# One opening stage rearranged: modulation on two engines, scores in groups, the first block routed group by group, 64 candidate pairs

## The chip, the core and the metric

The kernel runs on one core of a Trainium2 chip. The metric is the device time of one execution in microseconds; times quoted from a trace come from one profiled execution.

## The reference

A trunk of two layers over 512 tokens of width 1024, all in float32. Layer 0 mixes tokens with gated linear attention (4 heads, chunked, with a cumulative log gate), layer 1 with a forgetting attention of 16 heads. Ahead of every sub-layer stands a norm with shift and scale from a conditioning vector c, and each sub-layer's result is scaled by a gate from c: these 112 columns of 128 numbers are the *modulation*, `c @ mod_w + mod_b`, and need 112 tiles of 128x1024 weights. Every layer ends with a product-key expert retrieval, which dominates the time:

```python
q = (xb @ w_q).reshape(TB, PH, 2, PEER_DQ // 2)          # 8 heads, 2 halves of 128
s = jnp.einsum('thpd,hpnd->thpn', q, sub_keys)           # 128 keys per half
s_half, i_half = lax.top_k(s, K)                         # K = 16
cand = (s_half[:, :, 0, :, None] + s_half[:, :, 1, None, :]).reshape(TB, PH, K * K)
top_s, top_c = lax.top_k(cand, K)
i0 = jnp.take_along_axis(i_half[:, :, 0], top_c // K, axis=-1)
i1 = jnp.take_along_axis(i_half[:, :, 1], top_c % K, axis=-1)
idx = i0 * NK + i1                                        # 8 x 16 = 128 experts per token
a = gelu(einsum('td,thkd->thk', xb, u_tab[idx]))
out = einsum('thk,thkd->td', softmax(top_s) * a, v_tab[idx])
```

## The kernel before, in words

Tokens go in halves of 256 (`HALF`), each of two blocks of 128 (`TBH`). PLAN orders the stages: ("gla",0,0) and ("route",0,0) with no window of gathers; then four windows, the first three with the mixing and the routing of the next half beside them, the last with gathers alone. A window is 256 steps of two gathers each (512 gathers of 128 rows x 4 KB): U rows, of which VectorE forms dot products with the token (`dots_of`, line 858), and V rows, which TensorE mixes into PSUM (`mix_rows`, line 336). Both go through `ring`, 12 slots of 512 KB; GpSimd issues them (line 1550), each when its slot is used up. The interleaving of steps with stage work is fixed in the program: TensorE's `weave` and `fill_gap`, VectorE's `work` with a credit in us for each step, and `position`, which tells the other engines how far TensorE had come. `open_block` lets the first block's 64 steps start early, within the stage with no window.

The opening stage. SyncE issues x, the row c, constants, modulation tiles, `col` (biases and small columns), weight tiles (`wring`, 4 slots; tile j is issued when tile j-3 has started) and, between them by MODS_AFTER, more modulation tiles into 8 slots of the ring. VectorE multiplies a tile by c and sums it in one operation (`mods`, line 793), 64 of the 112. The other 48 go through 4 slots: GpSimd multiplies (line 1563), ScalarE sums (line 1307) and issues the next transfer. Their places in each engine's program are written by hand: VectorE's 6, 10, 2, 6, 12, 4, 4, 8 x 1 and 12.

`gla`: norm (`adaln`), projections q, k, g, v of one weight tile each (line 422, 16 matmuls), the gate, then eight levels of a doubling scheme: VectorE makes a difference (line 988) and its negative magnitude (992), ScalarE the exponential (1384), VectorE g_ql (998) and GpSimd g_kl (1585), TensorE multiplies them (486), VectorE keeps the masked part (981). Then inter-block products (510), head norm (1406, 530, 539), gain (1054) and output projections with a residual (833). `route`: norm, 16 query projections, four tiles of keys (570) for scores of the first and again of the second block; for each block VectorE finds the 16 largest of 128 sixteen times (`top16`), adds all 256 pairs for each of 8 heads, finds the 16 largest of them, splits the place into two names with a one-hot of 128x2048 for each side, and writes the indices and the softmax gate. ScalarE copies the second block's scores only after VectorE has left the first's (`s_free`). The first gather waits for `route_ready`, after the gate.

## Time and profile before

| | us |
|---|---|
| median of 3 runs (3442.32 to 3444.39) | 3442.72 |
| the profiled execution | 3442.35 |
| its span | 3440.2 |
| TensorE, VectorE, GpSimd busy | 2175.2, 2065.7, 2162.0 |
| first gather issued | 398.46 |
| bytes moved by DMA | 1257.64 MB |

Busy times are sums over the span; a matmul's end is modelled. In the table of stretches a share near 1 of the 16 DMA engines means that transfers run at full speed. In a timeline row the first two numbers are start and length, and the brackets hold how long the engine stood idle before and what ended that.

### The profile page before, as it was taken

The page shows a single profiled execution, that of the slowest core. Times are in us where ns is not written, and L with a number is a line of the kernel's source. Part 1 is how long each engine was busy: PE and PEld are TensorE (multiplying, and loading weights), DVE is VectorE, ACT ScalarE, POOL GpSimd, SP SyncE. Part 2 cuts the span into 40 slices and gives each one's busy share as a digit, 9 for nine tenths or more (in the row PEclk, how much of TensorE's full clock was granted, in tenths as well). Part 3 has the DMA queues.
Part 4 walks back from the last instruction along what each step waited for, and adds up shares of the span by engine and source line. Part 5 has one row for each costly group of instructions (what it writes and reads, how often), then busy time and mean ns, then how long its engine had stood idle before and what let it go on. Part 6 is the DMA issues. An engine that isn't in the chain of part 4 may idle for free. (4 is left out here: it accounts for less than half of the span.)

```text
span 3440.2 us, 29515 instructions
## 1 busy us (share of the span) xinstructions
PE 2175.2 (63%) x10056; PEld 1189.3 (35%) x10056; DVE 2065.7 (60%) x4390; ACT 403.1 (12%) x753; POOL 2162.0 (63%) x2117
## 2 busy tenths in 40 slices
PE   4858002687756788698837787799774730471077
PEld 3847001445641166334621176333561100110011
DVE  6863999614979177604889077512779459308900
ACT  2234001101100031211100021111110000000000
POOL 2564246676647765577557755367566777777775
PEclk8979555899879998698879998599787975796599
DMA  8657379899999999999999999689999999999999
GB/s 339 230 189 294 138 249 382 336 416 385 375 415 356 395 383 419 349 419 419 406 382 347 412 382 419 252 350 395 355 412 329 391 419 420 420 420 420 420 419 366
DMA packets 347310, 1257.64 MB, mean 366 GB/s; under 512 B 38416, under 2 KB 40592, under 8 KB 347168
## 3 DMA queue, kind: packets, MB, share of 16 engines
q0 software_dynamic: 294912, 1073.87, 78.7%
q1 hardware_dynamic: 45920, 158.87, 11.8%
q10 hardware_dynamic: 6336, 23.07, 1.9%
q8 instruction: 81, 1.33, 0.1%
q14 instruction: 61, 0.50, 0.0%
HBM read 1253.56 MB, written 2.10 MB: 365 GB/s over the span
## 5 line engine op out<-in xcount | busy, mean ns | idle before, releaser
L1550 POOL DMA_INDIRECT ring<-in_u,idx x1024 | 967.3, 945 | 665.0 <-DVE dots L858 425.4
L858 DVE CUSTOM_DVE_ANT_0 ring<-ring,h_now 128x1024 f32<-128x1024 f32 x976 | 1160.3, 1217 | 295.2 <-DMA ring<-in_u,idx 287.5
L1550 POOL DMA_INDIRECT ring<-in_v,idx_by_k x1024 | 1011.5, 988 | 408.0 <-issue 248.2
L336 PE MATMUL acc<-ring,spread 128*32 128x512 f32 x4096 | 934.0, 611 | 505.1 <-DMA ring<-in_v,idx_by_k 502.3
L336 PEld LDWEIGHTS acc<-ring,spread 128*32 128x32 f32 x4096 | 218.1, 110 | 1124.2 <-issue 1113.0
L422 PE MATMUL bank<-hT,wring 128*128 128x256 f32 x2048 | 461.1, 388 | 12.4 <-ACT tmp L1353 12.4
L422 PEld LDWEIGHTS bank<-hT,wring 128*128 128x128 f32 x2048 | 396.5, 195 | 79.7 <-issue 23.7
L1181 DVE TENSOR_REDUCE f_nm<-bank 128x1 f32<-128x128 f32 (+3 forms) x64 | 31.3, 491 | 324.9 <-PE bank L652 324.8
L1563 POOL TENSOR_TENSOR ring<-ring,htok 128x1024 f32<-128x1024 f32 x48 | 133.4, 2793 | 125.3 <-DMA ring<-in_mt 125.2
L858 DVE CUSTOM_DVE_ANT_0 ring<-ring,htok 128x1024 f32<-128x1024 f32 x48 | 57.4, 1226 | 248.5 <-DMA ring<-in_u,idx 248.1
L1353 ACT ACTIVATE tmp<-bank 128x256 f32<-128x256 f32 (+3 forms) x212 | 90.5, 436 | 507.6 <-PE bank L422 364.0
L793 DVE CUSTOM_DVE_ANT_0 ring<-ring,htok 128x1024 f32<-128x1024 f32 x64 | 105.8, 1682 | 69.0 <-DMA ring<-in_mt 68.5
L350 PE MATMUL h_now<-const,acts 128*128 128x128 f32 x8 | 3.5, 444 | 222.2 <-DVE acts L865 222.2
L422 PE MATMUL bank<-tmp,wring 128*128 128x256 f32 x512 | 115.3, 386 | 9.6 <-DVEq L1209 6.9
L878 DVE SCALAR_TENSOR_TENSOR xT<-h_now,mod,xT 128x128 f32<-128x128 f32 x64 | 17.2, 341 | 167.1 <-PE h_now L370 167.1
L358 PE MATMUL bank<-const,idxf 128*128 128x128 f32 x8 | 2.1, 320 | 174.6 <-DVE idxf L1123 122.7
L440 PE MATMUL bank<-hT,const 128*128 128x256 f32 x128 | 44.1, 519 | 103.8 <-DVEq L928 51.2
L422 PEld LDWEIGHTS bank<-tmp,wring 128*128 128x128 f32 x512 | 98.4, 194 | 26.4 <-DVEq L1209 7.6
L981 DVE COPY_PREDICATED tmp<-levmask,bank 128x512 f32<-128x512 uint8 x32 | 22.7, 732 | 132.5 <-PE bank L486 132.3
L858 DVE DVE_READ_ACCUMULATOR2_ANT dots<- 128x1 f32 x1024 | 84.1, 82 | 0.0
L1585 POOL TENSOR_TENSOR tmp<-tmp 128x1024 f32<-128x1024 f32 x16 | 46.4, 2900 | 58.9 <-ACT tmp L1384 48.3
L350 PEld LDWEIGHTS h_now<-const,acts 128*128 128x128 f32 x8 | 1.5, 188 | 226.4 <-DVE acts L865 225.6
(159 smaller groups left out, 2214.3 us busy)
## 6 DMA issues: line engine op xcount, KB each, us to landing
wring<-in_wt SPq DMA_DIRECT2D x224, 512.0 KB, 6.6
ring<-in_mt SPq DMA_DIRECT2D x68, 512.0 KB, 9.0
ring<-in_mt ACTq DMA_DIRECT2D x44, 512.0 KB, 5.1
ring<-in_u,idx POOLq DMA_INDIRECT x1024, 10.9
ring<-in_v,idx_by_k POOLq DMA_INDIRECT x1024, 7.5
xT<-in_xt SPq DMA_DIRECT2D x1, 2048.0 KB, 8.3
out_xt<-xT SPq DMA_DIRECT2D x2, 1024.0 KB, 10.1
htok<-in_crow SPq DMA_DIRECT2D x1, 512.0 KB, 9.1
```

Of the source, the lines that this page charges most:

```text
L336: mm = pe.matmul(acc[g * QUAD:(g + 1) * QUAD, c], spread[:, g, t * QUAD:(t + 1) * QUAD], ring[:, slot_of(s, i), 512 * c:512 * (c + 1)], st ...
L422: mm = pe.matmul(b[:, 0:HALF], w[:, c], src[:, c], start=c == 0, stop=c == DC - 1)
L440: mm = pe.matmul(b[:, 0:HALF], ones, hT[:, c], start=c == 0, stop=c == DC - 1)
L793: dve.tensor_tensor_reduce(w, w, c_row, 1.0, 0.0, ALU.mult, ALU.add, mod[:, j:j + 1])\
L858: dve.tensor_tensor_reduce(u, u, h, 1.0, 0.0, ALU.mult, ALU.add, dots[:, b % 2, k:k + 1]).then_inc(sem["dot_ready"], 1)
L878: ins = dve.scalar_tensor_tensor(x, bank_of(name)[:, i * P:(i + 1) * P], mod[:, 48 * l + 40 + c:48 * l + 41 + c], x, ALU.mult, ALU.add)
L981: freed(dve.copy_predicated(g_attn[:, tb], m, bank_of(name)[:].rearrange("p (a b) -> p a b", a=GLA_H)), name)
L1181: dve.tensor_reduce(f_nm[:, u % 2:u % 2 + 1], bank_of(name)[:, 0:keys], AX_X, ALU.max, negate=True)\
L1353: freed(act.activation(dst, src(b) if src else b, ACT.Copy, scale=scale), name)
L1550: pool.indirect_dma_start(ring[:, slot_of(s, i)], None, table, bass.IndirectOffsetOnAxis(ap=rows, axis=0))\
L1563: pool.tensor_tensor(ring[:, slot], ring[:, slot], c_row, ALU.mult).then_inc(sem["mod_scaled"], 1)
L1585: pool.tensor_tensor(g_kl, g_k, e3, ALU.mult).then_inc(sem["kl_ready"], 1)
```

## The change

All modulation tiles leave GpSimd and ScalarE: VectorE does 76 (12 ring slots, from SyncE, counts by hand 6, 10, 6, 3, 8, 7 x 1, 6, 8 x 2 and 14) and TensorE the last 36, as columns of one PSUM bank, right after the first half's scores; c stands in `col` for that, so TensorE waits for `col` at its start. `col` and the small weights are issued after 12 modulation tiles. GpSimd keeps gathers alone, and g_kl goes to VectorE. Queries and scores come in four groups of four lists, for both blocks with one load of the keys; both blocks have score buffers of their own, `s_free` goes. The first block is routed group by group while TensorE makes the next, the other blocks in one piece once both have all scores. Of 256 pairs only 64 are formed, which hold the 16 largest, and their place is decoded with 14 small operations. Gathers wait for the indices and no longer for the gate.

```diff
+NCAND = 64
+GROUP = 4
...
-DVE_SLOTS, POOL_SLOTS = 8, 4
-BY_POOL = 48
-MODS_DVE = [*range(40), *range(40 + BY_POOL, NMOD)]
-MODS_POOL = [*range(40, 40 + BY_POOL)]
-
-MODS_AFTER = {5: (24, 25), 6: (26, 27), 7: (28, 29), 8: (30, 31), **{9 + i: (32 + i,) for i in range(4)},
-              **{14 + i: (36 + i,) for i in range(8)}, **{24 + i: (44 + i,) for i in range(8)},
...
+MODS_DVE = NMOD - 36
+
+MODS_AFTER = {4: (28, 29), 5: (30, 31), 6: (32, 33), 8: (34, 35), 9: (36, 37), 10: (38, 39), 11: (40, 41), 12: (42, 43),
+              **{13 + 2 * i: (44 + i,) for i in range(6)}, 25: (50, 51, 52, 53, 54, 55, 56),
+              **{28 + i: (57 + 2 * i, 58 + 2 * i) for i in range(8)}, 38: (73, 74, 75)}
...
-                for j in range(HP):
-                    project(TILES[f"pq{l}"] + j, f"pq{r}.{j}", hT)
-                fill_gap(1)
-                taken(pe, f"pq{r}.{HP - 1}")
...
+                for g in range(HP // GROUP):
+                    mine = range(GROUP * g, GROUP * (g + 1))
+                    for j in mine:
+                        project(TILES[f"pq{l}"] + j, f"pq{r}.{j}", hT)
+                    fill_gap(1)
+                    taken(pe, f"pq{r}.{mine[-1]}")
+                    w, _ = tile(TILES[f"keys{l}"] + GROUP * g // DC)
+                    for tb in range(TBH):
+                        name = f"s{r}.{tb}.{g}"
+                        b = bank(name, tb)
+                        for i, j in enumerate(mine):
+                            mm = pe.matmul(b[:, i * P:(i + 1) * P], r_q[:, j, tb * P:(tb + 1) * P], w[:, j % DC],
+                                           start=True, stop=True)
+                            if i == 0 and tb == 0:
+                                mm.then_inc(sem["tile_started"], 1)
+                        done(mm, name)
                 if r == 0:
-
-
+                    mods()
                     open_block()
                     fill_gap(48)
+
+            def mods():
+
+                b = bank("mod_pe", 3)
+                for i in range(NMOD - MODS_DVE):
+                    w, _ = tile(TILES["mod_pe"] + i)
+                    for c in range(DC):
+                        mm = pe.matmul(b[:, i:i + 1], w[:, c], col[:, COL_C + c:COL_C + c + 1], start=c == 0, stop=c == DC - 1)
+                        if c == 0:
+                            mm.then_inc(sem["tile_started"], 1)
+                done(mm, "mod_pe")
...
+            pe.wait_ge(sem["col_loaded"], 16)
...
-            for d in range(DVE_SLOTS):
+            for d in range(NSLOT):
                 mods(d)
             sp.dma_start(col[:], cols).then_inc(sem["col_loaded"], 16)
-            for d in range(DVE_SLOTS, 2 * DVE_SLOTS):
+            sp.dma_start(wsmall[:].rearrange("p a c n -> p (a c n)"), small).then_inc(sem["small_loaded"], 16)
+            sp.dma_start(wg2[:], wgate).then_inc(sem["small_loaded"], 16)
+            for d in range(NSLOT, 16):
                 mods(d)
             for j in range(WR):
                 weights(j)
             sp.dma_start(view(tmp, 7168, 8 * P), masks).then_inc(sem["mask_loaded"], 16)
-            sp.dma_start(wsmall[:].rearrange("p a c n -> p (a c n)"), small).then_inc(sem["small_loaded"], 16)
-            sp.dma_start(wg2[:], wgate).then_inc(sem["small_loaded"], 16)
-            for i in range(POOL_SLOTS):
-                sp.dma_start(ring[:, DVE_SLOTS + i], mt[MODS_POOL[i]]).then_inc(m_ready[DVE_SLOTS + i], 16)
-            for d in range(2 * DVE_SLOTS, 3 * DVE_SLOTS):
+            for d in range(16, 28):
...
+                    full(dve, "mod_pe")
+                    freed(dve.tensor_copy(mod[:, MODS_DVE:], bank_of("mod_pe")[:, 0:NMOD - MODS_DVE]), "mod_pe")
+                    taken(dve, "mod_pe")
...
-                    mods(2)
+                    mods(6)
...
-                    mods(12)
+                    mods(14)
...
-                    mods(6)
-                else:
-                    mod_batch(40, 72)
...
+                if g == 0:
+                    mods(3)
...
-                    mods(12)
+                    mods(8)
+                e3 = g_e.rearrange("p (a b) -> p a b", a=GLA_H)
...
-                    dve.tensor_tensor(g_ql, g_q, g_e.rearrange("p (a b) -> p a b", a=GLA_H), ALU.mult)\
-                       .then_inc(sem["ql_ready"], 1)
+                    dve.tensor_tensor(g_ql, g_q, e3, ALU.mult).then_inc(sem["ql_ready"], 1)
+                    dve.tensor_tensor(g_kl, g_k, e3, ALU.mult).then_inc(sem["kl_ready"], 1)
+                    if g == 0:
+                        mods(1)
...
+                dve.wait_ge(sem["last_exp"], g + 1)
+                dve.tensor_tensor(g_kl, g_k, e3, ALU.mult).then_inc(sem["kl_ready"], 1)
                 keep(7)
                 dve.drain().then_inc(sem["attn_ready"], 1)
                 if g == 0:
-                    mods(4)
                     mod_batch(16, 24)
-                    mods(4)
+                    mods(6)
                 dve.wait_ge(sem["chunk_exp"], g + 1)
...
+                             (lambda: mods(2)) if g == 0 else lambda: None)
...
-                    taken(dve, f"s{r}.{tb}.3")
...
+                    if (r, tb) == (0, 0):
+                        for g in range(HP // GROUP):
+                            taken(dve, f"s{r}.{tb}.{g}")
+                            route_heads(l, r, tb, GROUP // 2 * g, GROUP // 2 * (g + 1))
+                    else:
+                        for block in range(TBH):
+                            taken(dve, f"s{r}.{block}.{HP // GROUP - 1}")
+                        route_heads(l, r, tb, 0, PH)
+                    route_gate(r, tb)
+                    if (r, tb) == (0, 0):
+                        open_block()
+                if r == 0:
+                    mod_batch(40, 72)
+            def route_heads(l, r, tb, first, last):
+                z, heads, n = ROUTING[r, tb], slice(first, last), last - first
+                lists, choices = slice(2 * first, 2 * last), slice(TOPK * first, TOPK * last)
+                top16(z.v[:, lists], z.i[:, lists], r_s[tb][:, lists])
+                mark(dve.tensor_copy(z.names[:, lists], z.i[:, lists]))
+                both = z.v[:].rearrange("p (h s) k -> p h s k", s=2)[:, heads]
+                va, vb, cand = both[:, :, 0], both[:, :, 1], z.cand[:, heads]
+                for at, a0, na, nb in ((0, 0, 1, 16), (16, 1, 3, 8), (40, 4, 4, 4), (56, 8, 8, 1)):
+                    mark(dve.tensor_tensor(cand[:, :, at:at + na * nb].rearrange("p h (a b) -> p h a b", a=na),
+                                           va[:, :, a0:a0 + na].unsqueeze(3).to_broadcast([P, n, na, nb]),
+                                           vb[:, :, 0:nb].unsqueeze(2).to_broadcast([P, n, na, nb]), ALU.add))
+                settle()
+                top16(z.ts[:, heads], z.tc[:, heads], cand)
+                link(dve.tensor_copy(z.max[:, heads].unsqueeze(2), z.ts[:, heads, 0:1]))
+                shifted = dve.tensor_tensor(z.ts[:, heads], z.ts[:, heads], z.max[:, heads].unsqueeze(2)
+                                            .to_broadcast([P, n, TOPK]), ALU.subtract)
+                if last == PH:
+                    shifted.then_inc(sem["top_ready"], 1)
+                    told("top_ready", TBH * r + tb + 1)
+                else:
+                    mark(shifted)
+                tc = z.tc[:, heads].rearrange("p a b -> p (a b)")
+                u, w, a, b = [x[:, choices] for x in z.u], [x[:, choices] for x in z.w], z.a[:, choices], z.b[:, choices]
+                mark(dve.tensor_scalar(u[0], tc, 3, None, ALU.logical_shift_right))
+                mark(dve.tensor_scalar(u[1], tc, 2, None, ALU.logical_shift_right))
+                mark(dve.tensor_copy(b, tc))
+                settle()
+                for i in range(2):
+                    mark(dve.tensor_copy(w[i], u[i]))
+                settle()
+                link(dve.tensor_scalar(a, w[1], -6.0, 0.0, ALU.add, ALU.max))
+                link(dve.scalar_tensor_tensor(a, w[0], -1.0, a, ALU.add, ALU.max))
+                link(dve.scalar_tensor_tensor(a, b, -48.0, a, ALU.add, ALU.max))
+                mark(dve.tensor_scalar(w[0], a, 8.0, 8.0, ALU.mult, ALU.add))
+                mark(dve.tensor_scalar(w[1], a, 4.0, 24.0, ALU.mult, ALU.add))
+                settle()
+                link(dve.scalar_tensor_tensor(w[0], a, 16.0, w[0], ALU.mult, ALU.min))
+                link(dve.tensor_tensor(w[0], w[0], w[1], ALU.min))
+                link(dve.scalar_tensor_tensor(w[0], a, 48.0, w[0], ALU.add, ALU.min))
+                link(dve.tensor_tensor(b, b, w[0], ALU.subtract))
+                work(3.0 * n / PH)
+                for side, which in enumerate((a, b)):
+                    hot = z.hot[:, choices]
+                    link(dve.tensor_tensor(hot, which.unsqueeze(2).to_broadcast([P, n * TOPK, TOPK]),
+                                           iota.unsqueeze(1).to_broadcast([P, n * TOPK, TOPK]), ALU.is_equal))
+                    by_head = hot.rearrange("p (h k) a -> p h k a", h=n)
+                    names = z.names[:].rearrange("p (h s) k -> p h s k", s=2)[:, heads, side]
+                    link(dve.tensor_tensor(by_head, by_head, names.unsqueeze(2).to_broadcast([P, n, TOPK, TOPK]), ALU.mult))
+                    work(5.0 * n / PH)
+                    mark(dve.tensor_reduce(z.sel[:, side, choices], hot, AX_X, ALU.add))
+                    work(2.3 * n / PH)
                     settle()
+                link(dve.scalar_tensor_tensor(a, z.sel[:, 0, choices], float(NK), z.sel[:, 1, choices], ALU.mult, ALU.add))
+                by_block = dve.tensor_scalar(idx[:, r % 2, tb * NSEL + TOPK * first:tb * NSEL + TOPK * last], a,
+                                             float(l * EXPERTS), None, ALU.add)
+                for_turn = dve.tensor_scalar(idxf[:, tb, choices], a, float(l * EXPERTS), None, ALU.add)
+                if last == PH:
+                    by_block.then_inc(sem["idx_ready"], 1)
+                    for_turn.then_inc(sem["idxf_ready"], 1)
+                else:
+                    mark(by_block)
+                    mark(for_turn)
+            def route_gate(r, tb):
+                z = ROUTING[r, tb]
+                dve.wait_ge(sem["top_exp"], TBH * r + tb + 1)
+                link(dve.tensor_reduce(z.sum, z.ts, AX_X, ALU.add))
+                link(dve.reciprocal(z.sum, z.sum))
+                link(dve.tensor_tensor(gate[:, r % 2, tb * NSEL:(tb + 1) * NSEL].rearrange("p (h k) -> p h k", h=PH), z.ts,
+                                       z.sum.unsqueeze(2).to_broadcast([P, PH, TOPK]), ALU.mult))
...
-                        pool.wait_ge(sem["route_ready" if kind == "U" else "vidx_ready"], b + 1)
+                        pool.wait_ge(sem["idx_ready" if kind == "U" else "vidx_ready"], b + 1)
                     for i in range(PAIR):
                         n = PAIR * s + i
                         if n < NSLOT:
-                            pool.wait_ge(sem["mod_used" if n < DVE_SLOTS else "mod_summed"],
-                                         len(MODS_DVE) if n < DVE_SLOTS else BY_POOL)
+                            pool.wait_ge(sem["mod_used"], MODS_DVE)
...
```

## Rows read from the trace of the kernel before

**Rows 1.** the page's table of busy time over the whole span

```profile
PE 2175.2 (63%) x10056; PEld 1189.3 (35%) x10056; DVE 2065.7 (60%) x4390; ACT 403.1 (12%) x753; POOL 2162.0 (63%) x2117
```

**Rows 2.** the table of stretches of the span, all engines

```profile
core 0: us, PE busy (x) PEld busy (x) DVE busy (x) ACT busy (x) POOL busy (x), PEclk, DMA share, GB/s
0.00:398.50 398.50, 242.73 (x1256) 206.10 (x1256) 264.31 (x430) 117.44 (x197) 163.06 (x62) 0.81 0.62 230
398.50:574.00 175.50, 1.20 (x3) 0.67 (x4) 168.03 (x414) 5.21 (x7) 102.91 (x108) 0.50 0.85 312
...
1020.00:1140.00 120.00, 78.34 (x325) 19.96 (x327) 109.15 (x408) 5.59 (x10) 87.62 (x80) 0.89 0.95 354
...
2790.00:3440.00 650.00, 249.09 (x1048) 61.35 (x1046) 317.88 (x536) 6.87 (x11) 473.17 (x504) 0.75 1.01 413
```

**Rows 3.** the timeline of the first 50 us: start, length, instruction, idle time before

```profile
7.75 0.85 SPq L724 DMA_DIRECT2D col<-in_cols  x1
...
11.15 5.85 PE L440 MATMUL bank<-hT,const 128*128 128x256 f32 x16 [11.15 <-DMA const<-in_consts]
...
19.63 0.42 DVE L810 TENSOR_SCALAR rms<-bank 128x256 f32<-128x256 f32 x1
...
36.72 4.04 ACT L1344 ACTIVATE hT<-hT,mod 128x256 f32<-128x256 f32 x8 [16.17 <-DVE mod L804]
...
39.23 5.38 PE L453 MATMUL bank<-hT,wsmall 128*16 128x256 f32 x16 [22.24 <-DMA wg<-in_wgate]
```

**Rows 4.** the page's DMA issues: count, KB each, median us to landing

```profile
wring<-in_wt SPq DMA_DIRECT2D x224, 512.0 KB, 6.6
ring<-in_mt SPq DMA_DIRECT2D x68, 512.0 KB, 9.0
...
col<-in_cols SPq DMA_DIRECT2D x1, 60.5 KB, 13.4
```

**Rows 5.** the timeline, TensorE from the gate to the last level

```profile
69.69 26.31 PE L422 MATMUL bank<-hT,wring 128*128 128x256 f32 x112 [12.40 <-ACT tmp L1353]
...
108.77 3.75 PE L486 MATMUL bank<-tmp 128*128 128x128 f32 x16 [12.77 <-issue]
...
173.43 1.95 PE L486 MATMUL bank<-tmp 128*128 128x128 f32 x16
```

**Rows 6.** VectorE's line 988, lengths in ns (shortest/median/longest)

```profile
L988 DVE TENSOR_TENSOR tmp<-tmp x14: 1210/2293/3412, 101.6 to 777.1; 128x1024 f32<-128x1024 f32 x14
```

**Rows 7.** the timeline from the last level to the first gather

```profile
194.79 3.75 PE L510 MATMUL bank<-tmp,kvmem 128*128 128x128 f32 x16 [16.25 <-DVE tmp L1016]
...
212.67 1.89 ACT L1406 ACTIVATE tmp<-kvmem 128x2048 f32<-128x2048 f32 x1
...
228.87 5.45 DVE L1054 SCALAR_TENSOR_TENSOR kvmem<-kvmem,col 128x1024 f32<-128x1024 f32 x2
...
234.38 29.36 PE L422 MATMUL bank<-kvmem,wring 128*128 128x256 f32 x128 [6.80 <-DVE kvmem L1054]
...
280.34 56.86 PE L422 MATMUL bank<-hT,wring 128*128 128x256 f32 x256
...
344.50 3.19 DVE L1064 MAX8 tmp<-tmp 128x8 f32<-128x128 f32 x16 [11.08 <-ACT tmp L1353]
...
398.46 1.11 POOL L1550 DMA_INDIRECT ring<-in_u,idx  x1 [57.12 <-DVE gate L1128]
```

**Rows 8.** VectorE's operations by form, from 344 to 398 us

```profile
L1112 DVE TENSOR_TENSOR tmp<-tmp,const 128x2048 f32<-128x2048 f32 x2 | 4.6, 2293 | 0.1
...
L1068 DVE FIND_INDEX8 tmp<-tmp 128x8 uint32<-128x256 f32 x8 | 3.2, 419 | 0.0
...
L1064 DVE MAX8 tmp<-tmp 128x8 f32<-128x256 f32 x8 | 2.7, 411 | 0.0
```

**Rows 9.** VectorE's dot products by form, from 398 to 574 us

```profile
L858 DVE CUSTOM_DVE_ANT_0 ring<-ring,h_now 128x1024 f32<-128x1024 f32 x94 | 108.7, 1214 | 0.2 <-issue 0.2
```

**Rows 10.** the timeline, TensorE's first matmul of the second half

```profile
573.73 6.15 PE L440 MATMUL bank<-hT,const 128*128 128x256 f32 x16 [51.22 <-DVEq L928]
```

**Rows 11.** the timeline, GpSimd's second g_kl of the second half

```profile
650.84 3.42 POOL L1585 TENSOR_TENSOR tmp<-tmp 128x1024 f32<-128x1024 f32 x1 [6.10 <-ACT tmp L1384]
```

More of the change, by code:

```diff
@@ L156, in build, with __init__ @@
         r_q = view(tmp, 0, HP, HALF)
-        r_s = view(tmp, 4096, HP, NK)
-        r_hot = view(tmp, 4096, NSEL, TOPK)
-        r_cand = view(tmp, 6144, PH, TOPK * TOPK)
-        r_v = view(tmp, 8192, HP, TOPK)
-        r_i = view(tmp, 8448, HP, TOPK, dt=U32)
-        r_if = view(tmp, 8704, HP, TOPK)
-        r_ts = view(tmp, 8960, PH, TOPK)
-        r_tc = view(tmp, 9088, PH, TOPK, dt=U32)
-        r_hu = view(tmp, 6144, NSEL, dt=U32)
-        r_hf = view(tmp, 6272, NSEL)
-        r_sel = view(tmp, 6400, 2, NSEL)
-        r_sum = view(tmp, 6656, PH)
-        r_max = view(tmp, 6664, PH)
+        r_s = [view(tmp, 4096 + tb * HP * NK, HP, NK) for tb in range(TBH)]
+        class Routing:
+            def __init__(self, lists, scratch):
+                mem, at = lists
+                self.v = view(mem, at, HP, TOPK)
+                self.i = view(mem, at + 256, HP, TOPK, dt=U32)
+                self.names = view(mem, at + 512, HP, TOPK)
+                self.ts = view(mem, at + 768, PH, TOPK)
+                self.tc = view(mem, at + 896, PH, TOPK, dt=U32)
+                mem, at = scratch
+                self.hot = view(mem, at, NSEL, TOPK)
+                self.cand = view(mem, at + 2048, PH, NCAND)
+                self.a = view(mem, at + 2560, NSEL)
+                self.b = view(mem, at + 2688, NSEL)
+                self.sel = view(mem, at + 2816, 2, NSEL)
+                self.u = [view(mem, at + i * NSEL, NSEL, dt=U32) for i in range(2)]
+                self.w = [view(mem, at + (2 + i) * NSEL, NSEL) for i in range(2)]
+                self.sum = view(mem, at, PH)
+                self.max = view(mem, at + 512, PH)
+        ROUTING = {(r, tb): Routing((tmp, 0) if tb else (tmp, 8192), (kvmem, 0) if (r, tb) == (0, 0) else (tmp, 1024))
+                   for r in range(2 * NHALF) for tb in range(TBH)}
         f_hk = view(tmp, 0, DC, HALF)
@@ L558, in route @@
                     done(mm, name)
-                for j in range(HP):
-                    project(TILES[f"pq{l}"] + j, f"pq{r}.{j}", hT)
-                fill_gap(1)
-                taken(pe, f"pq{r}.{HP - 1}")
-                for tb in range(TBH):
-                    for kt in range(2):
-                        w, _ = tile(TILES[f"keys{l}"] + kt)
-                        for half in range(2):
-                            name = f"s{r}.{tb}.{2 * kt + half}"
-                            b = bank(name, 2 * kt + half)
-                            for i in range(4):
-                                mm = pe.matmul(b[:, i * P:(i + 1) * P],
-                                               r_q[:, kt * 8 + half * 4 + i, tb * P:(tb + 1) * P],
-                                               w[:, half * 4 + i], start=True, stop=True)
-                                if half == 0 and i == 0:
-                                    mm.then_inc(sem["tile_started"], 1)
-                            done(mm, name)
+                for g in range(HP // GROUP):
[14 more added lines that the diff above has]
+                        done(mm, name)
@@ L1126, in route @@
-                    link(dve.tensor_reduce(r_sum, r_ts, AX_X, ALU.add))
-                    link(dve.reciprocal(r_sum, r_sum))
-                    dve.tensor_tensor(gate[:, r % 2, mine].rearrange("p (h k) -> p h k", h=PH), r_ts,
-                                      r_sum.unsqueeze(2).to_broadcast([P, PH, TOPK]), ALU.mult)\
-                       .then_inc(sem["route_ready"], 1)
-                    dve.drain().then_inc(sem["s_free"], 1)
-                    told("s_free", TBH * r + tb + 1)
```

148 lines of the change are left out of this document (27 added, 121 removed).

## The prediction

> **What bounds the kernel now.** I read the page's table of busy time first, then the table of stretches, then the timeline from the start of the span to the first gather, and last the waits. No engine is full: TensorE is busy for 63% of the span, VectorE 60%, GpSimd 63% [rows 1]. The stretches say more [rows 2]. In the last 650 us (2790 to 3440) the DMA engines move 413 GB/s at a share of 1.01 and 504 gathers of 0.524 MB are issued, one each 1.29 us: there the kernel runs at the speed of the transfers. Ahead of the first gather, at 398.46 us [rows 7], the share is 0.62 and 230 GB/s, and from there to 574 it is 0.85 and 312 GB/s with VectorE busy for 168.0 of 175.5 us. So the span has three parts: an opening of 398.5 us in which no gather can run, as nothing is routed yet; a stretch of 175.5 us in which VectorE routes the second block and forms 100 dot products; and the rest, mostly at the speed of transfers. The change touches the first two with all its force. An earlier first gather should move all that follows: from first gather to end the traffic is 2048 x 0.524 = 1074 MB of rows, 172 weight tiles (the page's 224 without the 52 of the opening, 90 MB; [rows 4]) and, after the change, some 26 tiles of modulation (14 MB), at 413 GB/s 2850 us, where the kernel takes 3042. Transfers can't swallow the gain.
>
> **The change part by part.** All times are those of the profiled execution.
>
> *A new wait at the start.* TensorE now waits for the small table `col` ahead of its first matmul. Today that matmul begins at 11.15 us, on the constants [rows 3]. `col` is issued at 7.75 behind eight modulation tiles and lands 13.4 us later, at 21.2 [rows 3, 4]; after the change it stands behind twelve. Four tiles more are 2.1 MB, some 5.4 us at the rate of the first 7.2 MB (about 19 us once they flow, my estimate), so it lands at about 26.5. The matmuls take 5.85 us cold, to 32.4. VectorE took their result at 19.63 and h was begun 17.1 us later, at 36.72 [rows 3]; now 32.4 + 17.1 = 49.5. What is queued behind this wait on TensorE is everything, and VectorE's reciprocal, ten of its modulation tiles and ScalarE's h wait for that. The small weights no longer hold up TensorE (it waited to 39.23 for them [rows 3]), since they are issued earlier. So the first projection stage begins at 50.1 in place of 39.2: 10.9 us lost.
>
> *The gate and the first projections.* Today TensorE does the first small matmuls, q0, the gate, q1 and q2 in 18.1 us (39.23 to 57.3) and then stands still for 12.4 us, to 69.69 [rows 3, 5], as VectorE first has modulation tiles that have not landed. In the changed order six of them come before the gate, transferred while TensorE was late, and the wait goes: 50.1 + 18.1 = 68.2 for q3, and seven tiles at 3.45 us (24.2) end at 92.4. VectorE is ready at about 90: gate to about 64, three tiles 3.5, scans 4 to 7, eight tiles 9.2, two operations, ScalarE's exponential and the two products 6.3. The first level starts at 92.6 (108.77 [rows 5]): 16.2 gained.
>
> *The level loop.* VectorE's 1024-wide operations take 1.21 us alone and up to 3.41 while GpSimd runs one of its own [rows 6]; with GpSimd empty they are all 1.2, and a level costs VectorE 7.4 us (six at 1.2), the product g_kl and one modulation tile included. But TensorE's own work fills the loop: levels follow each other at (173.43 - 108.77) / 7 = 9.24 us [rows 5], where two projections of 3.55 to 3.65 and 1.95 of level matmuls are 9.1. So three slow operations vanish and 3 us at most are won (cold matmuls of the first level, 1.8, and what followed them, 1.1). The last level ends at 92.6 + 63.7 = 156.3 (175.4).
>
> *From the loop to the mixing projections.* Between 175.4 and the inter-block matmuls at 194.79 [rows 7] VectorE does 8 modulation tiles, some of them beside GpSimd. Now: g_kl 1.2, two masks 1.4, batch 0.6, six tiles 6.9, two operations 1.4, in all 11.3 for 19.4: 167.6. ScalarE's square at 212.67 is 17.9 after them [rows 7], 6.2 of it four modulation sums that GpSimd delivers late; they are gone: 11.7. The two gain operations take 5.45 us under GpSimd [rows 7], 2.45 without. The projections that began at 234.38 begin at 167.6 + 11.7 + (228.87 - 212.67) + 2.5 = 198.0. Two modulation tiles ahead of each residual (2.8 us with it) fit below the 3.67 us of a projection [rows 7]. The query projections begin 46.0 later, as today (234.38 to 280.34): 244.0.
>
> *Queries, scores, first block.* The 16 query projections take 56.9 us, and today VectorE starts only at 344.50, after ScalarE has emptied late modulation sums, and gathers start 54.0 later [rows 7]. Priced from [rows 8], over 256 values a maximum takes 0.34 us and an index 0.40; over 128 a maximum takes 0.20 [rows 7]. By this slope an index or a replacement is 0.26 over 128 and 0.19 over 64, and a maximum 0.13 over 64, estimates. One group of four lists and two heads: first 16 of each list 4.9, names and candidates 0.7, second search 2.1, offset 0.4, the fifteen small operations of the decoding 2.4 (0.1 to 0.2 each), two sides of three 512-wide operations at 0.7 (2.29 for 2048 [rows 8]) 4.2, index 0.5: 15.2 us, 60.8 for four groups. TensorE needs four projections, a pause for ScalarE and eight matmuls, 15.5 us a group. VectorE starts when its 14 modulation tiles are in: the last three are issued with the fourth projection, 12 us after 244.0, and landing takes some 5 to 9 [rows 4], so at 244.0 + 19.5. Both engines need about the same; the sum is 19.5 + 60.8 + 0.7 for the issue: first gather at 325.0, for 398.46. **Gain 73.5 us.** Bounds: small operations at 0.30 each (a 128-wide one in full) add 6 a group, 24 in all; at 0.06 they take off 6.
>
> *The 36 tiles on TensorE.* They stand after the last scores, at 307, in front of nothing that TensorE has to do: it waits for the second block's indices. A tile is 8 loads at 0.12 us of TensorE, but only three are in flight; at a landing of 6.6 us [rows 4] a tile each 2.2 us, 79 us; at the 9.0 of the loaded opening, 108 us: the end is between 386 and 415. They are needed at about 435, when the second block is routed, and cost nothing as long as that holds. They share the transfers with gathers, though: to the start of the second GLA half (573.73, 175.3 after the first gather [rows 10]) 54.8 MB went, now 68.4 in about as long, 395 GB/s, close to the 413 of [rows 2]. Of this stretch VectorE's 100 dot products are 1.16 each [rows 9] and stay. The second block's routing gets shorter: second search 15.2 to 7.1, candidates 2.3 to 0.9, decoding 1.0 to 3.3, net 7.2. Against it I set 5 us of waiting for rows; nothing to 20 are the bounds. **Gain 2.** So the second half starts at 498.
>
> How two streams share an engine is in no row here, as no stretch has two that both want all. The Trainium skill (DMA: Bandwidth & Descriptors, queues, rings and completion order) says that each DMA engine goes round between its queues packet by packet. By it the modulation tiles would get every second packet, a gather would take 2.5 us for the 65 us that they last, 26 rows for the 30 that VectorE wants, and the wait would be 10 us in place of 5.
>
> *Later windows.* In the second GLA half GpSimd no longer does g_kl. At one of them it stood for 6.1 us and worked for 3.4, to 654.3, where a gather could only follow [rows 11]. One such stop in full, 9.5 us, is the upper bound, as later levels wait for rows themselves; 4 us, the part of it in which slots were free, the lower; I take 7. VectorE pays 1.2 for each beside it, in a loop that waits for rows. The other six routed blocks save 7.2 us of VectorE each, but while it routes, gathers go on: from 1020 to 1140 at 354 GB/s [rows 2], 17 us lost of 120. A routing shortened by 14 of 101 us gives back some 2 of these, and three more steps released on TensorE before the scores (four `fill_gap(1)` for one) let VectorE enter with fewer dot products left, 1 us: 3 us a window, **9** for three. Bounds: nothing to 14.4 a window.
>
> Sum: 73.5 + 2 + 7 + 9 = 91.5. From 3440.2 that is 3348.7; the execution's time is 2.2 us over its span, and the median 0.4 over that execution: 3351.
>
> **The rivals.** (a) *Transfers become the bound of the stretch after the first gather.* The tiles take half of the engines, VectorE waits 20 us for rows, and the grouped routing costs 0.3 us per small operation: 3351 + 15 + up to 20 = 3366 to 3386. For it: 395 of 413 GB/s asked. Against: twelve slots of rows ahead. Chance 0.18. (b) *Routing time counts in full in later windows*, as VectorE is busy for 109 of 120 us there: 14.4 a window and not 3, 3351 - 34 = 3317; against it, rows go on meanwhile. 0.12. (c) *The new wait on `col` costs nothing*, as small transfers overtake big ones: 11 us less, 3340; it landed in its place today, so 0.08. (d) *Slower.* The modulation tiles on TensorE become the gate: VectorE's batch and the second GLA half stand behind tile 36. With three in flight, tile 36 comes after today's start of the second half (573.73 [rows 10]), even with the 16 us of later gains, once a landing takes longer than (590 - 307) / 36 x 3 = 24 us; at 28 us it comes at 643 and the end is 53 later than today, 3496. Landings are 9.0 us in the loaded opening [rows 4]. Chance 0.03. (e) The stage does as said, but the rest is at transfer speed and gives back nearly all: 3437 to 3442; the account of bytes above speaks against it. 0.02.
>
> **How the numbers follow.** The forecast itself, 3351 with 3340 to 3365 around it, has 0.57. The range reaches from between (b) and the forecast to most of (a): 3322 to 3382; outside are half of (b), a little of (a), and (d) and (e), about 0.15. A measurement of this kernel tells 0.2%, 7 us, from no change: faster 0.95, same 0.02, slower 0.03.
>
> **What would show it.** Right: TensorE's first matmul at 26 and h at 49 us; no GpSimd arithmetic; first level at 93; query projections at 244; first gather at 325; second half at about 498, with the DMA share near 1 between; 33 gathers per 40 us in the last window, as now. Wrong: a first matmul at 11; a long wait of VectorE for rows after 325, or of its batch for the 36 tiles; a group's routing far over 15 us; a second half that starts early and an end that does not follow.

## The result and the profile after

The changed kernel takes 3384.23 us (3 runs, 3382.02 to 3384.33), for 3442.72 before: a ratio of 0.9827, with a 95% interval of 0.9805 to 0.9849. The prediction was 3351, with 3382 as the upper end of its range. The direction was right; the gain is 58.5 us where 91.5 were expected.

The opening came out nearly step by step. Predicted and measured, in us from the start of the span:

| | before | predicted | after |
|---|---|---|---|
| TensorE's first matmul | 11.15 | 26.5 | 27.14 |
| h begun | 36.72 | 49.5 | 49.48 |
| first level | 108.77 | 92.6 | 92.42 |
| query projections | 280.34 | 244.0 | 239.82 |
| first gather | 398.46 | 325.0 | 323.49 |
| second GLA half | 573.73 | 498 | 497.55 |
| end of the span | 3440.2 | 3348.7 | 3382.5 |

The last line is where it parts. From the second half to the end the kernel before takes 2866.5 us and the changed one 2885.0: 18.5 longer, where the forecast had it 16 shorter. The timelines of TensorE, GpSimd and VectorE after show the opening (start, length, instruction, idle time before); they answer to [rows 3, 5, 7, 10]:

```profile
27.14 5.21 PE L455 MATMUL bank<-hT,const 128*128 128x256 f32 x16 [27.14 <-DMA col<-in_cols]
50.23 5.51 PE L468 MATMUL bank<-hT,wsmall 128*16 128x256 f32 x16 [17.88 <-ACT hT L1402]
92.42 1.95 PE L501 MATMUL bank<-tmp 128*128 128x128 f32 x16
...
239.82 15.04 PE L437 MATMUL bank<-hT,wring 128*128 128x256 f32 x64
323.49 1.08 POOL L1591 DMA_INDIRECT ring<-in_u,idx  x1 [319.22 <-DVE idx L1191]
497.55 5.52 PE L455 MATMUL bank<-hT,const 128*128 128x256 f32 x16 [61.44 <-DVEq L953]
```

The page after, its busy times and transfers ([rows 1] before):

```profile
PE 2290.0 (68%) x10632; PEld 1302.9 (39%) x10632; DVE 1978.7 (58%) x4625; ACT 351.0 (10%) x657; POOL 1974.2 (58%) x2053
GB/s 337 222 176 220 409 409 348 409 409 304 408 383 393 377 409 402 352 409 407 407 362 390 380 409 400 192 409 355 392 409 367 397 410 410 409 409 409 409 409 355
```

and the stretches after, with the columns of [rows 2]:

```profile
0.00:323.50 323.50, 250.48 (x1354) 217.84 (x1355) 226.68 (x563) 65.75 (x104) 3.73 (x6) 0.91 0.65 234
323.50:498.00 174.50, 103.33 (x482) 102.80 (x483) 163.99 (x433) 3.39 (x3) 108.42 (x110) 0.50 1.02 403
...
2715.00:3382.00 667.00, 250.56 (x1052) 61.97 (x1049) 319.04 (x538) 6.87 (x11) 472.59 (x503) 0.75 1.01 403
2800.00:3000.00 200.00, 85.19 (x351) 20.71 (x353) 83.38 (x137) 1.82 (x4) 145.47 (x156) 0.77 1.03 409
```

The same 200 us of the kernel before:

```profile
2800.00:3000.00 200.00, 33.03 (x137) 8.15 (x137) 154.11 (x255) 1.82 (x4) 150.87 (x162) 0.60 1.03 419
```

In the last window nothing changed in what the program does; the transfers are saturated in both (a share of 1.03), and yet they bring 409 GB/s and not 419, 156 gathers in 200 us and not 162. Some 503 gathers of the window take 667 us, where [rows 2] has 504 in 650. Read along the GB/s row of the page: no slice goes over 410. The engines are not less busy, they are slower. The trace's records of single packets say by how much: of the packets of 4096 bytes between 2900 and 3200 us, nearly all take 159 ns before (mean 159.1); after, a fifth of them do and nearly all others take 160 to 172 (mean 163.0).

### The profile page after: what moved, and what is told of

The parts are those of the page before. It is cut to its first block and busy times, and to the rows that moved or that the text cites. A ratio compares the mean times of both kernels' runs of the same rounds, so it can differ in the third digit from the quotient of the medians.

```text
span 3382.5 us, 30691 instructions
## 1 busy us (share of the span) xinstructions
PE 2290.0 (68%) x10632; PEld 1302.9 (39%) x10632; DVE 1978.7 (58%) x4625; ACT 351.0 (10%) x657; POOL 1974.2 (58%) x2053
## 5 line engine op out<-in xcount | busy, mean ns | idle before, releaser
L437 PEld LDWEIGHTS bank<-hT,wring 128*128 128x128 f32 x2048 | 393.7, 194 | 64.8 <-issue 10.9
L883 DVE CUSTOM_DVE_ANT_0 ring<-ring,htok 128x1024 f32<-128x1024 f32 x48 | 57.4, 1224 | 273.2 <-DMA ring<-in_u,idx 272.4
L601 PEld LDWEIGHTS bank<-col,wring 128*128 128x128 f32 x576 | 119.4, 324 | 0.0
L601 PE MATMUL bank<-col,wring 128*128 128x1 f32 x576 | 119.4, 346 | 0.0
L816 DVE CUSTOM_DVE_ANT_0 ring<-ring,htok 128x1024 f32<-128x1024 f32 x76 | 89.4, 1221 | 22.5 <-DMA ring<-in_mt 22.2
L455 PEld LDWEIGHTS bank<-hT,const 128*128 128x128 f32 x128 | 32.3, 259 | 139.5 <-issue 88.8
```

What stands on the lines that cost most here:

```text
L437: mm = pe.matmul(b[:, 0:HALF], w[:, c], src[:, c], start=c == 0, stop=c == DC - 1)
L455: mm = pe.matmul(b[:, 0:HALF], ones, hT[:, c], start=c == 0, stop=c == DC - 1)
L601: mm = pe.matmul(b[:, i:i + 1], w[:, c], col[:, COL_C + c:COL_C + c + 1], start=c == 0, stop=c == DC - 1)
L816: dve.tensor_tensor_reduce(w, w, c_row, 1.0, 0.0, ALU.mult, ALU.add, mod[:, d:d + 1])\
L883: dve.tensor_tensor_reduce(u, u, h, 1.0, 0.0, ALU.mult, ALU.add, dots[:, b % 2, k:k + 1]).then_inc(sem["dot_ready"], 1)
```

## The experiments

Theory: `ring`, the buffer of the rows, was moved. c stands in `col` now, eight columns of 4 bytes more; `col` is laid out ahead of `ring`, so the compiled program has `ring` at byte 66336 of each partition instead of 66304. 66304 is a multiple of 256, and 66336 only of 32. Rivals: the transfer queue of ScalarE that is no longer used; the tables of rows lying elsewhere in DRAM; the chip.

**The buffer moved by 32 bytes more**, an unused tensor ahead of it:

```diff
+        sb("pad", [P, 8])
         ring = sb("ring", [P, NSLOT, D])
```

> The changed kernel with 32 unused bytes per partition in front of the row buffer `ring`. Theory (place of the buffer): the table `col` grew by eight columns, which moved `ring` from byte 66304 of each partition to 66336, from a multiple of 64 to one that is not, and each gather's rows are written at 409 GB/s instead of 420. With the pad `ring` starts at 66368, a multiple of 64 again: the last window moves 419 to 420 GB/s (33 gathers in 40 us), the stretch from the last turn of indices to the end shrinks from 667 to about 650 us, and the time goes from 3384 to 3320 to 3350 (2048 gathers at 0.034 us each are 69 us if every one counted; I expect 35 to 60 to count). Rivals (the queue of ScalarE that is gone, the place of the tables in DRAM, the chip): still 409 GB/s and 3384.

3385.68 us, 409 GB/s: my expectation was wrong, a multiple of 64 is not enough.

**The same 32 bytes in the kernel before**, with the same diff:

> The kernel before with the same 32 unused bytes per partition in front of `ring` and nothing else, which puts it at 66336. Theory (place of the buffer): the rate of the last window falls from 420 to 409 GB/s and the time rises from 3443 by 35 to 65 us, to 3478 to 3508. Rivals: 420 GB/s and 3443.

3489.94 us for 3439.45 without, ratio 1.0134 (1.0114 to 1.0153). Its last window:

```profile
2800.00:3000.00 200.00, 22.09 (x93) 6.08 (x91) 166.59 (x279) 5.25 (x8) 147.97 (x156) 0.56 1.03 410
```

Nothing but addresses differs, and the rate falls from 419 to 410, as in the changed kernel. The cost is 50.5 us.

**The two rivals**, each in the changed kernel: `c_row` issued by ScalarE (the page then has a queue q10 again), and the tables in DRAM as before.

```diff
-            sp.dma_start(c_row, crow).then_inc(sem["c_loaded"], 16)
...
+            act.dma_start(c_row, crow).then_inc(sem["c_loaded"], 16)
```

> The changed kernel, but the load of `c_row` is issued by ScalarE instead of SyncE, so that ScalarE's DMA queue is in use again as in the kernel before; `ring` stays at 66336. Theory (place of the buffer): 409 GB/s in the last window and 3384 within 5 us. Rival (a queue more or less changes how the transfers are served): 420 GB/s and 3320 to 3350.

```diff
+        def weight(i):
+            return wt[i] if i < NTILES else mp[i - NTILES]
```

> The changed kernel with the inputs in DRAM as before: 208 weight tiles and 112 modulation tiles ahead of the two tables of rows, and the 36 tiles for TensorE in a tensor of their own behind them; `ring` stays at 66336. Theory (place of the buffer): 409 GB/s and 3384 within 5 us. Rival (the tables of rows lie elsewhere in DRAM after the change and are read more slowly there): 420 GB/s and 3320 to 3350.

3385.69 and 3386.21 us, both at 409 GB/s. Both rivals fall. So does the chip: these four kernels ran on one, with the kernel before at 3439.45 us beside them.

**Which multiple, and which buffer.** Next `ring` at a multiple of 128, at one of 512 (56 columns instead of 24 in the diff), and `ring` left where it is with the buffers behind it moved (24 columns behind it, none ahead).

```diff
+        sb("pad", [P, 24])
         ring = sb("ring", [P, NSLOT, D])
+        sb("pad2", [P, 8])
```

> The changed kernel with 96 unused bytes per partition in front of `ring` and 32 behind it: `ring` starts at byte 66432, a multiple of 128 as in the kernel before (66304), and all that lies behind it is moved by 128 and so keeps its place within 128. The last experiments gave 409 GB/s for 66336 and 66368 (multiples of 32 and of 64) and moving the kernel before by 32 bytes cost it 50 us. Theory (start of the rows on a multiple of 128 bytes): 420 GB/s in the last window and 3384 - 50 = 3334, 3322 to 3345. Rival 1 (256 bytes are needed): 409 GB/s and 3384. Rival 2 (it is another buffer behind `ring` whose place matters): 409 GB/s and 3384.

> The changed kernel with 224 unused bytes in front of `ring` and 32 behind it: `ring` starts at 66560, a multiple of 512 (the kernel before: a multiple of 256 and not of 512). Theory (128 bytes are enough): the same as with a multiple of 128, 420 GB/s and 3334. Rival 1 (256 bytes are needed): 420 GB/s here and 409 with a multiple of 128 alone. A rate over 420 would say that more than 256 is of use.

> The changed kernel with `ring` left at 66336 and 96 unused bytes behind it, so that `spread`, the tokens, indices, gates and scratch lie as in the kernel before within 128 bytes. Theory (the rows' buffer is what matters): 409 GB/s and 3384 within 5 us. Rival (a buffer behind `ring` matters): 420 GB/s and 3334.

3389.34, 3335.83 and 3388.43 us. Only the second brings the rate back; in it the buffers behind `ring` lie exactly as in the changed kernel within 256 bytes. Its last window:

```profile
2800.00:3000.00 200.00, 114.20 (x473) 27.45 (x473) 50.52 (x83) 1.82 (x4) 151.09 (x161) 0.86 1.03 420
```

My expectation that 128 would do was wrong: 256 it is, and not 512, as the 66304 of the kernel before is no multiple of 512. The kernel with `ring` at 66560 has a ratio of 0.969 (0.9674 to 0.9707); the unmoved change is worth 106 us, 48 more than it brought. I call it *the aligned kernel* below.

**The wait for `col`.** With `ring` at 66432, `col` is issued before `const`:

```diff
+            sp.dma_start(col[:], cols).then_inc(sem["col_loaded"], 16)
             sp.dma_start(const[:], consts).then_inc(sem["const_loaded"], 16)
```

> As the kernel with `ring` at 66432, and the load of `col` issued ahead of `const` instead of behind twelve modulation tiles. My account of the opening (TensorE's wait for `col` costs 10.9 us): TensorE's first matmul at 11 to 13 us instead of 27.1, h at 37 to 39 instead of 49.5, but VectorE still needs the same modulation tiles from the transfers for the first level (ready at about 90), so the first gather comes 2 to 8 us ahead of 323.5 and the time is that much under the kernel with `ring` at 66432. Rival (the transfers set the opening, the wait costs nothing): first gather at 323 and the same time within 1 us.

3374.07 us, 15.3 less than with `ring` at 66432 alone. TensorE's timeline:

```profile
11.69 6.38 PE L457 MATMUL bank<-hT,const 128*128 128x256 f32 x16 [11.69 <-DMA const<-in_consts]
38.33 4.92 PE L470 MATMUL bank<-hT,wsmall 128*16 128x256 f32 x16 [20.26 <-ACT hT L1404]
```

The projections begin 12.8 us earlier than with `ring` at 66432 alone (38.33 for 51.13), and the first gather is at 315.02 for 325.19: my account of the wait was right, and my doubt that VectorE's tiles would swallow most of it was wrong.

> The changed kernel with `ring` at 66560 (a multiple of 256) and the load of `col` ahead of `const`: both finds together. With `ring` at 66560 alone it took 3335.8; `col` first alone took 15.3 us off (3374.1 after 3389.3, first gather 10.2 us earlier). If the two add up: 420 GB/s in the last window, first gather at 314 to 315, and 3320 to 3327. Rival (the earlier opening is partly swallowed at the higher rate): 3327 to 3336.

3323.87 us (5 runs), ratio 0.9658 (0.9645 to 0.9672): the two finds add up, at 12 us for `col`.

**Do the weights want a multiple of 256 too?** In both kernels `wring` lies at 41088, 128 over one. One kernel puts it on a multiple (32 columns ahead of `xT`), one 32 bytes further off, both with `ring` at 66560.

```diff
+        sb("pad0", [P, 8])
         wring = sb("wring", [P, WR, DC, P])
```

> `ring` at 66560 as before, and 128 unused bytes ahead of `xT`, so that the weights' buffer `wring` starts at 41216, a multiple of 256, in place of 41088 (128 over one). Theory (every buffer that transfers fill wants a multiple of 256): 136 MB of weights go a little faster; 33280 packets at 4 ns less, over 16 engines, are 8.3 us if the engines are the bound at all of them, so 3336 less 2 to 8. Rival (the rule holds for `ring` alone, since in the run with `ring` at 66560 the weights' packets already took 159 ns): 3336 within 2 us.

The kernel that ran had the load of `col` ahead as well, which the text on record leaves out, so it stands against the last one: 3324.09 to 3323.87. The runs of the two spread over 13 and 8 us, so the times alone could hide a gain of 2 us; the weights' packets, at 159 ns or less in 99% of cases between 330 and 3300 us for 98%, show none.

> `ring` at 66560, and 32 unused bytes ahead of `wring`, which then starts at 41120 (not even a multiple of 64). Theory (every destination counts, in steps under 128 too): the weights' packets go from 159 to some 163 ns on average and the time up by 2 to 8 us, to 3338 to 3344. Rival (only the rows' buffer counts): 3336 within 2 us, weights' packets at 159 ns.

3337.29 for 3335.83, within the spread of the runs; its weights' packets take 159 ns or less in 98% of cases between 330 and 3300 us, as with `wring` at 41088. Then places were exchanged; the first of two:

```diff
+        ring = sb("ring", [P, NSLOT, D])
         wring = sb("wring", [P, WR, DC, P])
...
-        ring = sb("ring", [P, NSLOT, D])
```

> The changed kernel with `ring` and `wring` in each other's order: `ring` starts at 41088, where the weights' buffer was (128 over a multiple of 256), `wring` at 90240. [...] If the start of each row within 256 bytes decides: 409 GB/s in the last window and 3384 to 3389, as with `ring` at 66432. Rival (41088 is a good place, as the weights' packets, which took 159 ns there, suggest): 420 GB/s and 3336.

> The changed kernel with `ring` at 50176, a multiple of 256, and `wring` behind it at 99360, 32 over one. If only the rows' buffer counts by its size of traffic and every place on a multiple of 256 is good for it: 420 GB/s and 3336 to 3339, with the weights' packets at 159 ns as in the run with `wring` at 41120. If weights suffer too once they lie above, their packets take 162 ns or more between 330 and 3300 us.

3386.61 us and 409 GB/s with `ring` in the weights' place; 3333.59 us and 420 GB/s with `ring` at 50176 and `wring` off by 32 behind it, weights' packets again at 159 ns in 98%. The place within 256 bytes decides for the rows, in both regions tried; for the weights no cost shows at an offset of 32, 128 or 160. Why they are spared stays open.

**The later windows.** The aligned kernel is 15 us under the forecast. First, longer routing in the six blocks of the later windows:

```diff
-                    link(dve.tensor_tensor(hot, ...
+                    for _ in range(4 if r and not side else 1):
+                        link(dve.tensor_tensor(hot, ...
```

> `ring` at 66560, and in each of the six blocks routed in the later three windows one comparison (128x2048, 2.3 us of VectorE) is made four times instead of once: 6.9 us more a block, 41 us in all, with no other work put beside it. My step (of 14.4 us a window that routing got shorter, 2 come back, as gathers go on meanwhile): 3336 + 6 = 3342, 3336 to 3348. Rival (routing time counts in full in the later windows): 3336 + 41 = 3377.

3355.76 us: 19.9 of 41.4 us count, between the two theories and outside the range of mine. Then the steps released among the query projections (`fill_gap`): with each the program moves on by two gathers, and where these are V rows TensorE uses them up and their slots come free. The aligned kernel has one such step in each of four groups.

```diff
-                    fill_gap(1)
+                    fill_gap(1 if r == 0 or g == 3 else 0)
```

> `ring` at 66560, and in the later three windows only the last of the four groups of query projections has `fill_gap(1)`, as in the kernel before. My step (the four steps released early are worth 1 us a window): 3336 + 3 = 3339. Rival (they make the stretches ahead of the routing shorter, where the kernel with `ring` at 66560 won 11.7 us that my sum doesn't have: -4.0, +4.9 and +10.8 in the three windows): 3345 to 3351, and in the fourth window the 128 gathers ahead of the routing take 212 us again and not 201.

> `ring` at 66560, and `fill_gap(2)` in each of the four groups in the later three windows. My step: a step more or less is worth nothing much, 3336 within 3 us. Rival (released steps are what shortens those stretches): one to three us a window off, 3327 to 3333; or, if the first four already empty what is ready, the same with TensorE waiting for rows ahead of the scores, 3336 to 3345.

3362.97 us with one a window, 3335.83 with four, 3315.35 with eight: 27 and then 20 us. Both times my step failed and the rival was right in direction, but too small. The 30 us that end with the indices of the first block of the last routing show why, in the kernel before, with one step, four and eight, in this order, one view of each:

```profile
2617.90:2647.90 30.00, 24.25 (x105) 6.71 (x104) 29.39 (x76) 1.99 (x3) 19.99 (x16) 0.80 0.83 279
```

```profile
2529.40:2559.40 30.00, 14.22 (x73) 4.01 (x73) 29.05 (x108) 1.51 (x3) 15.13 (x13) 0.75 0.63 216
```

```profile
2517.90:2547.90 30.00, 22.41 (x114) 6.27 (x112) 29.04 (x108) 0.31 (x1) 22.74 (x20) 0.98 0.94 341
```

```profile
2504.20:2534.20 30.00, 22.75 (x98) 5.49 (x96) 29.08 (x110) 0.31 (x1) 23.91 (x21) 1.00 1.01 402
```

VectorE routes all the time in each (29 of 30 us) and frees few slots. GpSimd issues 16 gathers before, then 13, 20 and 21 (in the whole 47 us of this block's routing 21, 30 and 33 in the last three); with one step a window the transfers stand still for over a third of the stretch (a share of 0.63), with eight not at all. My reading is that what goes on meanwhile hangs on how many rows TensorE had been allowed to use up ahead; at 1.25 us a gather the 9 more with four steps are 11 us, near the 9 a window that the times show. The other two windows were not read this way.

**The finds together**: `ring` at 66560, `col` first, and `fill_gap(2)` or `fill_gap(3)`:

> `ring` at 66560, `col` ahead of `const`, and `fill_gap(2)` in each group in the later three windows. If all three add up: 3315.4 - 12.0 (3323.9 against 3335.8) = 3303, 3300 to 3308. Rival (some of it is the same gain twice): 3308 to 3316.

> The same with `fill_gap(3)`. Going from one step in all to four took 27 us off, from four to eight 20 us. If the gain goes on: 3285 to 3297. Rival (twelve steps are more than are ready, so TensorE waits for rows ahead of the scores): 3303 to 3320.

3304.61 us, ratio 0.9594 (0.958 to 0.9609), and 3303.53 us, ratio 0.9595 (0.958 to 0.9611). They add up at two steps; a third gives nothing. Either is faster than both kernels, the changed one by 80 us.

## Why the prediction was right and wrong

*The new wait at the start*: right in size and place, 27.14 for 26.5. That it was 10.9 us lost is borne out: with `col` first the first gather comes 10.2 us earlier and the time falls by 12 to 15. What the few us beyond 10.2 are stays open.

*Gate, first projections, level loop*: 92.42 for 92.6. The last level ends at 156.2 for 156.3.

*From the loop to the projections*: the mixing projections begin at 193.29 for 198.0, an error of 4.7 in operations that shrank more than I took. Of the 4.2 us that were left of it at the query projections 2.7 were lost again. The last three modulation tiles came late, as said: VectorE waited 7.02 us for the first of them and began with the lists 20.7 us after the query projections, for 19.5. The rest went in the four groups. Below are this wait, the first operation on the lists, and the indices of the first two groups.

```profile
256.82 1.23 DVE L816 CUSTOM_DVE_ANT_0 ring<-ring,htok 128x1024 f32<-128x1024 f32 x1 [7.02 <-DMA ring<-in_mt]
...
260.54 0.87 DVE L1092 MAX8 tmp<-tmp 128x8 f32<-128x128 f32 x4
...
276.02 0.18 DVE L1191 TENSOR_SCALAR idx<-kvmem 128x32 uint32<-128x32 f32 x1
291.69 0.18 DVE L1191 TENSOR_SCALAR idx<-kvmem 128x32 uint32<-128x32 f32 x1
```

*Queries, scores, first block*: from one group's indices to the next are 15.67 us, for 15.2. The gain to the first gather is 75.0 for 73.5. The unseen small operations, which had bounds of 6 us a group, fell near the value taken.

*The 36 tiles on TensorE*: hidden, as said, but with another bound than said. I had the landings as their bound, with an end at 386 to 415. They end at 425, and the bound is TensorE. Below are all its loads for these tiles, and two stretches; the first stretch counts these instructions alone (TensorE busy, its loads, granted clock, DMA share, GB/s), the second all engines:

```profile
L601 PEld LDWEIGHTS bank<-col,wring 128*128 128x128 f32 x576 | 119.4, 324 | 0.0
...
306.20:310.00 3.80, 3.75 (x35) 3.80 (x35) 1.00 0.81 232
...
340.00:380.00 40.00, 40.00 (x189) 40.00 (x189) 39.63 (x166) 0.00 (x0) 21.06 (x23) 0.50 1.03 409
```

Two things were off. The trace has 576 loads, 16 a tile, two for each matmul of the program, and I counted 8. And one load with its matmul follows the other every 0.11 us only in the first 4 us, at a granted clock of 1.00 (35 in 3.8 us); from 310 us on the clock is 0.50, the lower level, and it is every 0.21 us (189 in 40 us). So a tile keeps TensorE for 3.3 us where I had 8 x 0.12, under 1. (The mean of 324 ns is the length of one load, and loads overlap.) The cover was thin: behind them TensorE waited only 9.73 us for the second block's indices, which is three tiles at 3.3 us (119.4 / 36).

```profile
435.67 0.45 PE L373 MATMUL bank<-const,idxf 128*128 128x128 f32 x1 [9.73 <-DVE idxf L1193]
```

The rival in which these tiles become the gate asked for landings of 24 us; TensorE's own pace had brought it nearer than the landings did. VectorE's wait for rows was 8.0 us for 5, and the second half began at 497.55 for 498. Whether two streams share the engines packet by packet, as in the prediction's other sum of 10 us, was not put to the test: TensorE took a tile only every 3.4 us. At 403 GB/s the stretch ran at a share of 1.02: transfers were its bound to within a few us. Rival (a) was near in mechanism, but its price was small: with an aligned `ring` the stretch from the first gather to the second half is 3.5 us shorter (170.5 for 174.1).

*Later windows*: here the forecast fails, by a term that it lacked and one that it mis-sized. The step that failed is "33 gathers per 40 us in the last window, as now": I carried the rate of [rows 2] over to the changed kernel as if it belonged to the chip, and it belonged to the address of `ring`. Nothing in the diff touches the gathers of the last window; `NCOL` grew by `DC`, and that moved `ring`. Price: 47 to 54 us (3440.2 - 3335.2 is 105.0 with an aligned `ring`, 57.7 without; 50.5 in the kernel before; 53.5 from `ring` at 66432 to 66560). The Trainium skill (DMA: Bandwidth & Descriptors, How a descriptor splits into AXI transactions) says that a transaction starts at a multiple of 256 bytes: where a run starts between two of them, its first transaction begins at the one below, and the bytes ahead of the run are fetched in vain. Here it was the place written that moved. The trace agrees with the 256 and, for the rows, with a loss for each of 32, 64 and 128. It agrees less with the size: by the page's count of 32-byte beats a row of 4096 bytes would want, as an estimate, 129, 130 and 132 in place of 128, 0.8 to 3.1% more, but the packets' means are 163.0, 163.0 and 163.2 ns after 159.1, some 2.5% for all three.

The mis-sized term is the four `fill_gap(1)` for one. I set 1 us a window, from the dot products that VectorE would find done; measured are 27 us over three windows, 9 each. By my reading of the stretches above, a step released ahead of a routing is traffic during the routing, as a gather can't start before its slot is used up. The other two terms hold less well than the total suggests. The kernel with one step a window shows them alone. It issues its 257th gather at 721.2, where the kernel before does at 806.7: 85.5 earlier, for 82.5 by my sum (73.5 + 2 + 7). At the end of the span it is 81.3 ahead (3440.2 - 3358.9), so all that followed gave nothing, where I had 6 for shorter routing. Half of what was added to the routing counted, and nothing of what was taken away shows by itself, presumably since slots were then the limit. That is not shown: the new order, in which both blocks' scores come before either routing, was not taken apart from the shorter routing. Of the rivals, (b), routing time in full, is refuted by both. (c), (d) and (e) did not come. It is chance that 3384 lies within the 3366 to 3386 of (a) and misses the upper end of the range, 3382, by only 2: both were drawn for another cause.

## What to carry to other kernels

A rate read in one kernel holds for another only if the buffers that the transfers fill start where they did: when a diff changes the size of any tensor laid out ahead of the hot buffer, look at its address, and put it on a multiple of 256 bytes. If a stretch that the change doesn't touch moves fewer GB/s at the same full share, it need not be contention in the program: the length of single packets shows it. And where slots are freed by two engines and one of them goes off to other work, release steps of the other ahead of it, up to where one more gains nothing (here eight a window).

## What the runs showed of the hardware

A row buffer off a multiple of 256 bytes costs 2.5% of the transfer rate (409 to 410 for 419 to 420 GB/s), for offsets of 32, 64 and 128. The loss came back at another address (41088) and in both kernels. It is not the gathers' doing: between 10 and 25 us the modulation tiles, plain transfers into the same buffer, take 159 ns a packet without exception before, and only 23% of them do after. Weight tiles of the same size, in a buffer 32, 128 or 160 bytes off, show no such loss while `ring` is aligned; when it is not, their packets slow down with those of the rows (30% at 159 ns or less in the changed kernel). Matmuls of one column, each with a load of weights of its own (128x128 float32), follow each other every 0.21 us at a granted clock of 0.50 and every 0.11 us at 1.00; each matmul of the program is two of them in the trace.
